# Prompt attention: the turned probabilities of both groups copied out by ScalarE in one operation

## The edit

ScalarE's copy reads both banks (4 and 5) in one operation and writes both halves of the tile; VectorE's copy is gone, with its semaphore and the waits for it.

```diff
@@ pe_prompt @@
                 if u:
                     pe.wait_ge(S("pt_a"), at("pt_a", u))
-                    pe.wait_ge(S("pt_d"), at("pt_d", u))
@@ pe_values @@
             pe.wait_ge(S("pt_a"), at("pt_a", u + 1))
-            pe.wait_ge(S("pt_d"), at("pt_d", u + 1))
@@ turned @@
-            return v.rearrange("p (x w) -> p x w", w=width_of(i, br))[:, :, 0:keys_of(i, br)[1] * P]
+            return v.rearrange("p g (x w) -> p (g x) w", w=width_of(i, br))[:, :, 0:keys_of(i, br)[1] * P]
@@ act_prompt @@
-                act.activation(turned(PT[0:kk, u % 2, 0, :], u), turned(ps[0:kk, 4, :], u), ACT.Copy)\
+                act.activation(turned(PT[0:kk, u % 2], u), turned(ps[0:kk, 4:6, :], u), ACT.Copy)\
                     .then_inc(S("pt_a"), 1)
@@ dve_prompt @@
             for u, (i, br, _) in enumerate(UNITS):
-                kk = keys_of(i, br)[2]
                 if u + 1 < len(UNITS):
                     dve_softmax(dve, T, link, u + 1)
-                dve.wait_ge(S("pt_ready"), at("pt_ready", u + 1))
-                if u >= 2:
-                    dve.wait_ge(S("pv_ready"), at("pv_ready", u - 1))
-                dve.tensor_copy(turned(PT[0:kk, u % 2, 1, :], u), turned(ps[0:kk, 5, :], u)).then_inc(S("pt_d"), 1)
```

More of the change, by code:

```diff
@@ L135 @@
     "ml_ready nat_full0 nat_full1 nat_full2 nat_full3 nm_ready o_mm o_out o_used odroot "
-    "osq_ready oss_ready osum co_ready cb_t cb_out p_exp p_used pe_in pool_stage pool_step pt_a pt_d pt_ready pv_ready "
+    "osq_ready oss_ready osum co_ready cb_t cb_out p_exp p_used pe_in pool_stage pool_step pt_a pt_ready pv_ready "
     "pw_in pw_ready qr_ready r_ready r_used recip rest_in rope_in rot_ready rot_used rows_st rw_in s_ready sd_in "
@@ L152 @@
     "o_mm": 2, "o_out": 2, "o_used": 12, "odroot": 1, "osq_ready": 1, "oss_ready": 1, "osum": 1, "co_ready": 12, "cb_t": 12, "cb_out": 12,
-    "p_exp": 26, "p_used": 22, "pe_in": 64, "pool_step": 11, "pt_a": 26, "pt_d": 26, "pt_ready": 26, "pv_ready": 26,
+    "p_exp": 26, "p_used": 22, "pe_in": 64, "pool_step": 11, "pt_a": 26, "pt_ready": 26, "pv_ready": 26,
     "pw_in": 16, "pw_ready": 1, "qr_ready": 6, "r_ready": 5, "r_used": 10, "rope_in": 16, "rot_ready": 6,
```

## The program it belongs to

```python
def masked_softmax(s, mask):
    s = jnp.where(mask, s.astype(jnp.float32), -1e30)
    m = jnp.max(s, axis=-1, keepdims=True)
    e = jnp.where(mask, jnp.exp(s - m), 0.0)
    d = jnp.sum(e, axis=-1, keepdims=True)
    return e / jnp.maximum(d, 1e-30)
...
    # block(i): 128 queries; three branches (compressed, selected, window keys), here the last
    s = jnp.einsum('bqghd,bkgd->bghqk', qr, kwb) * scale
    p = masked_softmax(s, m_win)
    o_win = jnp.einsum('bghqk,bkgd->bqghd', p.astype(vwb.dtype), vwb)
    o = (g[..., 0:1] * o_cmp.reshape(B, QB, H, Dh) + g[..., 1:2] * o_sel.reshape(B, QB, H, Dh)
         + g[..., 2:3] * o_win.reshape(B, QB, H, Dh))
```

## Where the time went without the edit

| | before |
|---|---|
| median of three runs | 2672.9 us (2672.33 to 2675.42) |
| the profiled execution's own time | 2676.31 us |
| its span | 2674.4 us |
| TensorE matmul busy | 2527.0 us (94%) |
| VectorE busy | 1410.6 us (53%) |
| ScalarE busy | 857.7 us (32%) |
| mean granted TensorE clock | 0.967 of full speed |
| ScalarE's copy of the turned probabilities | 52 in all, 28 of them 128x512, 16 of 128x384, 8 of 31x512 |
| VectorE's copy | the same 52 |

### Its profile

One profiled execution on the slowest core, in us unless ns is written; L12 is line 12 of the kernel. 1 busy time (PEld: TensorE's weight loads), 2 busy tenths in 40 slices (PEclk: granted clock), 3 DMA queues, 4 the chain that ended last, 5 costly groups with the idle time before them and its releaser, 6 DMA issues.

```text
span 2674.4 us, 53121 instructions
## 1 busy us (share of the span) xinstructions
PE 2527.0 (94%) x22743; PEld 2383.6 (89%) x22743; DVE 1410.6 (53%) x2049; ACT 857.7 (32%) x1530; POOL 57.1 (2%) x56
## 2 busy tenths in 40 slices
PE   6999999998899889999989999999988998999998
PEld 5999998996578889999989999989855787999997
DVE  3444325866866664442264442279577766544423
ACT  4222224235521342222242222231355214322222
POOL 0000000010010000000000000000100000000000
PEclk9999999998979999999999999999979899999998
DMA  3323333413020223332323332343300202233332
GB/s 102 93 87 93 89 95 89 115 43 92 1 64 15 81 60 91 90 94 87 89 71 93 88 94 87 88 118 88 89 23 24 54 27 60 87 91 89 90 95 68
DMA packets 406371, 206.91 MB, mean 77 GB/s; under 512 B 51604, under 2 KB 403646, under 8 KB 406128
## 3 DMA queue, kind: packets, MB, share of 16 engines
q1 hardware_dynamic: 406208, 204.55, 27.0%
HBM read 197.86 MB, written 11.30 MB: 78 GB/s over the span
## 4 chain that ended last, share of the span: by engine, by line
PE 84%; DVE 10%; ACT 3%; issue 2%; DMA 0%; SPq 0%; POOL 0%; DVEq 0%; ACTq 0%; POOLq 0%
PE ps L555 21%; PE ps L558 21%; PE ps L556 20%; PE ps L329 2%; PE ps L331 2%; PE ps L330 2%; PE ps L292 2%; PE ps L1312 1%; PE ps L1414 1%; PE ps L365 1%; PE ps L1397 1%; PE ps L1454 1%; DVE rstd L464 1%; PE ps L2079 1%; PE ps L1688 1%
## 5 line engine op out<-in xcount | busy, mean ns | idle before, releaser
L555 PE MATMUL ps<-xnH,wH 128*128 128x260 f32 x3232 | 845.5, 283 | 8.3 <-DVE wL L543 4.9
L556 PE MATMUL ps<-xnL,wH 128*128 128x260 f32 x3232 | 840.7, 282 | 0.0
L558 PE MATMUL ps<-xnH,wL 128*128 128x260 f32 x3232 | 650.2, 283 | 0.0
L555 PEld LDWEIGHTS ps<-xnH,wH 128*128 128x128 f32 x3232 | 609.3, 189 | 11.7 <-ACT rstd L409 5.9
L556 PEld LDWEIGHTS ps<-xnL,wH 128*128 128x128 f32 x3232 | 607.3, 188 | 0.2
L543 DVE TENSOR_TENSOR wL<-nat,wH 128x1024 fp32r<-128x1024 f32 (+1 forms) x336 | 389.9, 1181 | 403.6 <-ACT wH L539 402.5
L558 PEld LDWEIGHTS ps<-xnH,wL 128*128 128x128 f32 x3232 | 497.5, 188 | 0.0
L539 ACT ACTIVATE wH<-nat 128x1024 fp32r<-128x1024 f32 (+1 forms) x336 | 343.2, 1024 | 422.6 <-DMA nat<-in_ffn_down 190.6
L556 PE MATMUL ps<-actL,wH 128*128 128x260 f32 x1296 | 338.7, 283 | 0.0
L555 PE MATMUL ps<-actH,wH 128*128 128x260 f32 x1296 | 338.7, 283 | 0.0
L558 PE MATMUL ps<-actH,wL 128*128 128x260 f32 x1296 | 261.0, 282 | 0.0
(11 more groups left out here) (376 smaller groups left out, 3463.7 us busy)
## 6 DMA issues: line engine op xcount, KB each, us to landing
nat<-in_ffn_gate SPq DMA_DIRECT2D x88, 512.0 KB, 3.7
nat<-in_ffn_up SPq DMA_DIRECT2D x88, 512.0 KB, 3.7
nat<-in_ffn_down SPq DMA_DIRECT2D x64, 512.0 KB, 4.0
nat<-in_w_in SPq DMA_DIRECT2D x36, 512.0 KB, 3.8
nat<-in_ffn_down SPq DMA_DIRECT2D x32, 384.0 KB, 3.3
nat<-in_w_out SPq DMA_DIRECT2D x48, 128.0 KB, 2.8
big<-in_cmp_w SPq DMA_DIRECT2D x8, 512.0 KB, 7.2
nat<-in_w_in SPq DMA_DIRECT2D x16, 256.0 KB, 3.3
```

The source lines that it names most:

```text
L555: pe.matmul(out, wH[:, slot(u), k, :], x[:, t], start=first and k == 0, stop=False)
L556: pe.matmul(out, wH[:, slot(u), k, :], xl[:, k0 + k, t], start=False, stop=False)
L558: ins = pe.matmul(ps[:, bank + h, 0:HALF], wL[:, slot(u), k, :], x[:, half(h)], start=False, stop=last and k == nk - 1)
```

## Forecast, written ahead of the run

TensorE bounds the whole kernel, but VectorE part of prompt attention; -6.7 + 1.6 = -5.1 us per layer, -10.2 us over two, gives 2662.7 us from 2672.9, range 2655.5 to 2668.5 us.

## On the chip

Run time stayed within half a per cent, down by 0.33%.

| | before | after |
|---|---|---|
| median, same chip | 2672.87 us (20 runs, 2665.1 to 2676.34) | 2663.55 us (20 runs, 2657.75 to 2670.47) |
| ratio after/before | | 0.9967, 95% interval [0.9958, 0.9976] |
| span of the profiled execution | 2674.4 us | 2657.1 us |
| mean granted TensorE clock in it | 0.967 | 0.972 |
| ScalarE busy | 857.7 us | 878.1 us |

The ratio times 2672.9 us is 8.8 us less, interval 6.4 to 11.2 us. Two single profiles cannot be subtracted for this: the spans differ by 17.3 us, and a second profile of the changed kernel, taken later, had 2667.0 us at a clock of 0.969.

The account below looks back on a forecast made before the run.

Parts of the forecast that it names:

- Nothing is won where TensorE is the bound: Later in prompt attention, where TensorE is busy 27.87 of 28 us, the change was to win nothing.
- About 6.7 us a layer won in VectorE's stretch: In prompt attention where VectorE is the bound, removing its copy was to save 11 x 0.61 = 6.7 us per layer.
- The count of eleven units: About eleven units of each layer were said to lie in VectorE's stretch, each saving 0.61 us.
- The 1 us for the next limit: In VectorE's stretch, about 1 us per layer was taken off the gain where TensorE becomes the next limit.
- the waits: Two or three short waits of VectorE for the transposes before its copy were to go, perhaps 1 us more gain per layer.
- ScalarE's longer copy: Copy 0.46 us longer, counted where ScalarE feeds TensorE directly, about 3.5 units: 1.6 us a layer added.
- The first three units: At the start of each layer's attention, the first two units were each to pay the 0.46 us longer ScalarE copy.
- The other side: ScalarE becomes the gate in nine units a layer with four or eight exponentials: 8.3 us more, 2681 us; chance of slower 0.04.

## Afterwards

### Why the prediction was right, and where its sum was not

The prediction was 2662.7 us, 10.2 us less than before; 8.8 us less was measured (6.4 to 11.2). The main cause of the outcome is the one it named: in the middle of each layer's attention VectorE, which also does key work for the recurrent mixer there (units 4 to 11 of 26), sets the pace, and its copy was time on the path. Below, the first stretch is units 0 to 2 of a layer, the middle one units 3 to 14, the last one units 15 to 24, each measured from the start of one of ScalarE's copies to that of another.

Runs and rows show it. With an operation of the copy's length (the filler) put back on VectorE, waiting for nothing, the gain shrank from 8.8 to 1.9 us (ratio 0.9993). With one copy for both banks in units 3 to 14 alone and two copies elsewhere, the kernel was 13.1 us faster than before; with it in all other units alone it was 3.7 us slower. Units 8 to 11 took 17.7 and 17.6 us before, 15.7 us after in both layers, and 17.6 us again with the filler, whatever the granted clock (0.81 to 0.90 before and with the filler, 0.89 and 1.00 after).

Point by point:

- *Nothing is won where TensorE is the bound.* Right: from unit 15 on the stretch took 32.8 us before and 33.2 us after at a granted clock of 1.00 (33.5 us before at 0.98), and the filler there changed nothing (33.2). But it is a balance of two things: with the copy gone from VectorE and ScalarE's kept short (one bank only, so half of the attention is not computed), the stretch took 31.8 us.
- *About 6.7 us a layer won in VectorE's stretch: eleven units of 0.61 us, 1 us more for waits, 1 us less where TensorE becomes the next limit.* This term was too large. The middle stretch went from 52.7 and 52.2 us to a mean of 47.5 over four layers, 5.0 us. The count of eleven units missed: units 3 to 11, nine, became shorter, while units 12 to 14 took 9.5 us before and 9.3 and 9.5 us after. The 1 us for the next limit missed too, in size and in engine: VectorE's busy time fell by about 7.3 us a layer and 2.4 us of it came back as VectorE waiting, and not only for TensorE. Its combining step now waits 2.1 and 1.0 us for ScalarE's copy of the coefficients (0.0 before), and its mask steps 2.6 and 2.8 us, nearly all of it for TensorE's scores (0.5 before).
- *What the 5.0 us are made of.* The run with the filler splits them: 3.6 us are VectorE's time. The remaining 1.35 us fit the waits and hand-overs of its copy (VectorE had stood idle 1.3 us a layer before the copies there), but no run isolates them. The prediction had put the waits at 1 us.
- *ScalarE's longer copy: 0.46 us in 3.5 units a layer, 1.6 us.* The longer copy was 0.42 us (1036 against 612 ns). With the copy shortened to one bank the last stretch fell by 1.4 us and the middle by 0 to 0.3 us, so the size, 1.4 to 1.7 us by the windows, was near; its place was so only in part. (By the ratios that kernel is 9.4 us faster than the changed one, of which the windows show 3; the rest stays open.) The prediction had two such units at the beginning, one where the stretch changes hands and one at the end, and said that the copy fits behind scores and values in TensorE's stretch. The chain of waits after the change shows it on the path there, start and duration (L1464 is an exponential, L1484 the copy, L1413 the transposes):

```profile
696.69 0.70 ACT wks L1484
...
699.54 0.71 ACT wks L1484
...
712.98 0.86 ACT big L1464 x3
713.84 0.92 ACT wks L1484
714.77 0.14 issue
...
727.61 0.92 ACT wks L1484
728.53 0.14 issue
728.66 1.08 PE ps L1413 x8
729.76 1.03 ACT wks L1484
```

  ScalarE's copy comes behind the exponentials of the next unit. Where these had ended late, the copy was not covered by scores and values: twice where the stretch changes hands, once in its middle and twice at its end.
- *The first three units.* The prediction counted two longer copies, 0.9 us. This step missed: the first stretch grew by about 2 us a layer (14.1 to 16.1 us on average over all profiles), and not by the copy's length, since with ScalarE's copy shortened to one bank it took 16.5 us. There TensorE ran longer at the half clock. The chain of the changed kernel in the second layer, start and duration (L1413 transposes, L1397 scores, L1452 values, L1433 the spreading of the coefficients):

```profile
1939.29 1.94 PE ps L1413 x8
1941.22 1.85 PE ps L1397 x16
1943.07 1.90 PE ps L1452 x4
1944.97 1.91 PE ps L1433 x16
1946.88 1.90 PE ps L1413 x8
1948.78 2.01 PE ps L1397 x8
1950.79 1.02 PE ps L1452 x4
1951.81 0.87 PE ps L1433 x16
```

  TensorE was the chain from 1939.3 us on, and L1433 needed 1.91 us for what it did in 0.87 us at 1951.8, once the clock had risen. Keeping the two copies in the first three units alone took the ratio from 0.9968 to 0.9946 on the same chip. Why the clock rises later with one copy was not isolated, and as the intervals overlap, [0.9956, 0.9979] and [0.9928, 0.9963], the size is uncertain.
- *The other side.* ScalarE as the gate in all units with four or eight exponentials, 2681 us, did not come about (there are ten such units a layer and not nine, so its sum would have been 2682 us): ScalarE is busy 30.6 us of 47 to 48 in the middle stretch and still waits for VectorE.

By the windows the change is worth 5.0 - 2.0 = 3.0 us a layer, with the last stretch as it was, 6 us in all; by the ratio 8.8 us. The difference lies within what single profiles of the same kernel differ by (2657.1 and 2667.0 us), and was not traced further. So the step from the terms to the total is not shown in full: by the windows both terms were off in the same direction, a gain of 5.0 where 6.7 was forecast and a cost of 2.0 where 1.6 was, and that 10.2 us came so near to 8.8 is in part luck.

### What to carry to other kernels

Work taken from an engine is worth its time only in the stretch where that engine sets the pace, and there less than its time as soon as another engine is close: here 7.3 us of busy time gave 5.0 us, and the last three units of the stretch, 12 to 14, gave next to nothing. The same form need not be the best in every stretch of a loop: one copy over two banks only in the units where VectorE is the bound came out at 0.9951, the same form everywhere at 0.9967, though their intervals, [0.9938, 0.9964] and [0.9958, 0.9976], overlap a little. A change of who copies can be tested by a filler of the same length that nobody waits for: it separates an engine's time from the waits around it.

### What the runs showed of the hardware

- One activation reads two neighbouring PSUM banks, 128x1024 elements, in 1036 ns; two of 128x512 would be 2 x 612 = 1224 ns, 188 ns more: the fixed part is paid once.
- TensorE's granted clock stayed at half (1.2 GHz) from the first transposes at 1939.3 us to about 1951 us in the changed kernel's second layer, with TensorE busy without a pause from 1939.3 us, while the kernel before rose to full speed (2.4 GHz) in its first units. The same kernel in its first layer had 0.77 in that stretch instead of 0.62. The Trainium skill, "TensorE: Matmul & The Clock Gate", section "What's actually happening", says that the moment at which the clock rises varies from run to run of the same kernel; these profiles agree (0.62, 0.63, 0.66 and 0.77 in the four layers of the changed kernel).
- A few us between two runs of one kernel can be the clock: of 20 runs of the changed kernel the shortest, 2657.75 us, had a mean granted clock of 0.976, and the longest, 2670.47 us, had 0.966.
- Where VectorE is busy 96% of the time, TensorE's clock does not show in the time: units 8 to 11 of the kernel before took 17.7 us at a granted clock of 0.90 and 17.6 us at 0.81.
